# Minima and exponentials ahead of late splits, value pages two mixing groups later, head squares in parts

**Profile.** One profiled execution on the slowest core, in us unless ns is written; L12 is line 12 of the kernel. 1 busy time (PEld: TensorE's weight loads), 2 busy tenths in 40 slices (PEclk: granted clock), 3 DMA queues, 4 the chain that ended last, 5 costly groups with the idle time before them and its releaser, 6 DMA issues.

```text
span 824.5 us, 13300 instructions; the slowest of 8 cores (817.9 to 824.5 us)
## 1 busy us (share of the span) xinstructions
PE 772.7 (94%) x5726; PEld 683.5 (83%) x5726; DVE 416.4 (51%) x510; ACT 345.4 (42%) x475; POOL 89.8 (11%) x58
## 2 busy tenths in 40 slices
PE   5999999999999999999899997979989998699995
PEld 5999999999999999999799984668878854366653
DVE  4432333333332333332875574554432759989996
ACT  5422222323222222222545354444452677678873
POOL 0000000000000000000525572200200014200000
PEclk9999999999999999999999999889998989899998
DMA  8423221223223223221432869755683899879970
GB/s 253 166 103 104 103 103 64 91 103 103 67 87 103 103 103 104 103 103 52 137 109 97 117 175 329 252 179 179 170 244 134 264 331 305 303 236 329 345 265 14
DMA packets 25802, 134.62 MB, mean 163 GB/s; under 512 B 4992, under 2 KB 6528, under 8 KB 11724
## 3 DMA queue, kind: packets, MB, share of 16 engines
q1 hardware_dynamic: 22576, 123.55, 45.4%
q0 software_dynamic: 2592, 9.18, 3.9%
q10 hardware_dynamic: 576, 1.05, 0.5%
HBM read 132.34 MB, written 1.43 MB: 162 GB/s over the span
## 4 chain that ended last, share of the span: by engine, by line
PE 83%; DVE 7%; DMA 6%; ACT 2%; issue 1%; POOL 0%; ACTq 0%; SPq 0%
PE ps L378 56%; PE ps L401 16%; PE ps L1464 3%; DVE w_lo L334 3%; DMA v_page<-in_cache_v,pages_i 3%; DMA w_raw<-in_gr 2%; ACT w_hi L331 1%; PE ps L1484 1%; PE ps L1487 1%; PE ps L1513 1%; DMA xT<-in_x 1%; PE ps L1445 1%; PE ps L1522 1%; PE ps L1436 1%; POOL v_page L1747 0%
## 5 line engine op out<-in xcount | busy, mean ns | idle before, releaser
L334 DVE TENSOR_TENSOR w_lo<-w_raw,w_hi 128x1024 fp32r<-128x1024 f32 x150 | 188.3, 1264 | 217.0 <-ACT w_hi L331 216.8
L331 ACT CAST w_hi<-w_raw 128x1024 fp32r<-128x1024 f32 x152 | 158.3, 1047 | 162.6 <-PE ps L378 114.8
L378 PE MATMUL ps<-xh,w_hi 128*128 128x258 f32 (+1 forms) x896 | 184.6, 288 | 10.9 <-DVE w_lo L909 8.5
L378 PE MATMUL ps<-xl,w_hi 128*128 128x258 f32 (+1 forms) x896 | 182.8, 286 | 0.0
L378 PE MATMUL ps<-xh,w_lo 128*128 128x258 f32 (+1 forms) x896 | 182.6, 285 | 0.0
L378 PEld LDWEIGHTS ps<-xh,w_hi 128*128 128x128 f32 x896 | 140.6, 192 | 11.3 <-DVE xl L906 8.5
L378 PEld LDWEIGHTS ps<-xl,w_hi 128*128 128x128 f32 x896 | 141.4, 192 | 0.0
L378 PEld LDWEIGHTS ps<-xh,w_lo 128*128 128x128 f32 x896 | 140.6, 191 | 0.0
L334 DVE TENSOR_TENSOR w_lo<-w_late,w_hi 128x1024 fp32r<-128x1024 f32 x62 | 76.1, 1249 | 12.1 <-ACT w_hi L331 12.0
L331 ACT CAST w_hi<-w_late 128x1024 fp32r<-128x1024 f32 x66 | 68.4, 1048 | 20.1 <-PE ps L401 15.4
L378 PE MATMUL ps<-hh,w_hi 128*128 128x258 f32 x352 | 71.1, 283 | 0.0
(11 more groups left out here) (284 smaller groups left out, 968.9 us busy)
## 6 DMA issues: line engine op xcount, KB each, us to landing
w_raw<-in_up SPq DMA_DIRECT2D x29, 1024.0 KB, 5.3
w_raw<-in_down SPq DMA_DIRECT2D x15, 1024.0 KB, 4.9
w_late<-in_up SPq DMA_DIRECT2D x13, 1024.0 KB, 7.5
w_late<-in_down SPq DMA_DIRECT2D x8, 1024.0 KB, 11.6
w_raw<-in_ka SPq DMA_DIRECT2D x4, 1024.0 KB, 4.9
w_raw<-in_qa SPq DMA_DIRECT2D x4, 1024.0 KB, 4.9
w_raw<-in_gr SPq DMA_DIRECT2D x4, 1024.0 KB, 14.2
w_raw<-in_ga SPq DMA_DIRECT2D x4, 1024.0 KB, 6.5
```

Of the source, the lines that this page charges most:

```text
L331: nc.scalar.copy(high, raw).then_inc(hi_split, 1)
L334: nc.vector.tensor_tensor(low, raw, high.bitcast(F32), ALU.subtract).then_inc(lo_split, 1)
L378: mm = nc.tensor.matmul(ps[:, bank + half, 0:c.stop - c.start], a, m[:, c], start=first and pas == 0, stop=last and pas == 2)
```

**Starting point.**

| what | value |
|---|---|
| median of 3 runs | 825.82 us (824.42 to 828.52) |
| profiled execution | 826.58 us |
| its span, slowest core | 824.5 us (cores 817.9 to 824.5 us) |
| PE, DVE, ACT busy | 94%, 51%, 42% of the span |
| PE, share of the chain that ended last | 83% |
| DVE, DMA, ACT, share of that chain | 7%, 6%, 2% |

**Computes.**

```python
qa, ka, va, qr, kr, vr, gr, ga, gb = jnp.split(x @ w_in, IN_OFFSETS, axis=-1)
# A: differential attention, 8 heads, two maps each
s = jnp.einsum('bqhmd,bkhmd->bhmqk', q, k) * (DA_HEAD_DIM ** -0.5)
s = jnp.where(causal, s + bias[:, None], -jnp.inf)
p = jax.nn.softmax(s, axis=-1)
a = p[:, :, 0] - lam * p[:, :, 1]
o = jnp.einsum('bhqk,bkhd->bqhd', a, v)      # samples: k and v from 8 pages of cache and the 4 new rows
oa = rms_norm(o) * subln_g * (1.0 - lam_init)
# B: retention, 4 heads
o_r = scores(qr, kr) @ vr + qr @ state
ob = rms_norm(o_r) * silu(gr)
m = sigmoid(ga) * (oa @ w_pa) + sigmoid(gb) * (ob @ w_pb)
```

**Patch.** VectorE and ScalarE take the first two heads' minima and exponentials before they split the pieces up to `qr + 3` plus four. Gate 8 stands ahead of the first mixing group. The projection `va_pair(3)` and the groups 8 and 9 stand ahead of `value_rows(4..7)`; before, the pages came ahead of all three. The squares for the head norms are made in parts of 3, 3 and 2 with splits of pieces of `vr` between them, and VectorE splits two pieces of `vr` ahead of the scaling of the heads.

```diff
--- before.py
+++ after.py
@@ -699,7 +699,6 @@
             split.ahead(FIRST["qr"] + 1)
             done(act, FIRST["qr"] + 3)
             nc.scalar.copy(qr_row[0:NQ], ps[0:NQ, 6, :]).then_inc(q_kept, 1)
-            split.ahead(FIRST["qr"] + 3)
 
 
             def exp(h):
@@ -745,6 +744,7 @@
 
             exp(0)
             exp(1)
+            split.ahead(FIRST["qr"] + 3)
             upto_gate(0)
             act.wait_ge(q_turned, 2)
             nc.scalar.copy(qrT[:], ps[:, 7, :].rearrange("p (h c) -> p h c", c=P)[:, :, 0:NQ]).then_inc(q_built, 1)
@@ -759,6 +759,7 @@
                     nc.scalar.activation(p_dec[0:ROWS], p_dec[0:ROWS], ACT.Exp, bias=dec_min[0:ROWS], scale=-1.0,
                                          accum_out=dec_sum[0:ROWS]).then_inc(d_exped, 1)
                     keep_gate(0)
+            upto_gate(8)
             z_hi(0)
             upto_gate(9)
             act.wait_ge(d_pT, 1)
@@ -800,29 +801,39 @@
             upto_va(7)
             keep_o(3)
 
-            def head_deviations(i, row, heads, cols):
+            def head_squares(row, heads, cols, first, last):
 
                 n = D // heads
-                for h in range(heads):
+                for h in range(first, last):
                     c = slice(n * h, n * h + n)
                     sq = nc.scalar.activation(square[0:NQ, c], row[0:NQ, c], ACT.Square, accum_out=ss[0:NQ, cols][:, h:h + 1])
-                sq.then_inc(hn_squared, 1)
+                return sq
+
+            def head_deviations(i, row, heads, cols, first=0):
+
+                n = D // heads
+                head_squares(row, heads, cols, first, heads).then_inc(hn_squared, 1)
                 act.wait_ge(hn_squared, i + 1)
                 nc.scalar.activation(sd[0:NQ, cols], ss[0:NQ, cols], ACT.Sqrt, bias=eps[0:NQ], scale=1.0 / n).then_inc(hn_sd, 1)
 
             z_hi(8)
+            z_hi(9)
             act.wait_ge(d_valued, 1)
             for j in range(GROUPS):
                 keep = nc.scalar.copy(o_row[OWN:NQ, 2 * DV * j:2 * DV * j + 2 * DV], ps[GROUP * j:GROUP * j + TDEC, 4, 0:2 * DV])
             keep.then_inc(d_kept, 1)
-            for n in range(9, 12):
+            for n in range(10, 12):
                 z_hi(n)
             nc.scalar.copy(zr_parts[0][:, :, :, OWN:NQ], x1_hi[:, :, OWN:NQ].unsqueeze(2).broadcast_to([P, KD, HR, TDEC])
                            ).then_inc(z_new, 1)
             act.wait_ge(d_kept, 1)
             act.wait_ge(o_kept, HA)
             upto_gate(17)
-            head_deviations(0, o_row, HA, slice(0, HA))
+            head_squares(o_row, HA, slice(0, HA), 0, 3)
+            split.ahead(FIRST["vr"])
+            head_squares(o_row, HA, slice(0, HA), 3, 6)
+            split.ahead(FIRST["vr"] + 1)
+            head_deviations(0, o_row, HA, slice(0, HA), 6)
             split.ahead(FIRST["vr"] + 3)
             done(act, FIRST["vr"] + 3)
             nc.scalar.copy(or_row[0:OWN, 0:512], ps[0:OWN, 2, :]).then_inc(vr_kept, 1)
@@ -1043,7 +1054,7 @@
             nc.vector.tensor_tensor(kr_new[0:TDEC].rearrange("p (h c) -> p h c", c=RK),
                                     ps[0:TDEC, 5, :].rearrange("p (h c) -> p h c", c=RK),
                                     kdec_s[0:TDEC].unsqueeze(2).broadcast_to([TDEC, HR, RK]), ALU.mult).then_inc(st_rows, 1)
-            split.ahead(FIRST["qr"] + 3)
+            split.ahead(FIRST["qr"] + 1)
 
 
             def low(h):
@@ -1103,8 +1114,9 @@
             low(0)
             low(1)
             coefficients(0)
+            split.ahead(FIRST["qr"] + 3)
+            coefficients(1)
             upto_gate(0)
-            coefficients(1)
             upto_gate(1)
             for h in range(4):
                 aT_low(h)
@@ -1133,8 +1145,9 @@
                     steps.mark(nc.vector.reciprocal(dec_rec[0:ROWS], dec_sum[0:ROWS]))
                     steps.wait()
                     nc.vector.tensor_scalar(dec_coef[0:ROWS], dec_base[0:ROWS], dec_rec[0:ROWS], None, ALU.mult).then_inc(d_coef, 1)
+            coefficients(5)
+            upto_gate(8)
             z_lo(0)
-            coefficients(5)
             upto_gate(9)
             z_lo(1)
             upto_gate(11)
@@ -1576,9 +1590,9 @@
                 if h < 3:
                     gate(2 * h + 2)
                     gate(2 * h + 3)
+            gate(8)
             pe.wait_ge(d_low, 1)
             mix(0)
-            gate(8)
             gate(9)
             n = HA * TDEC
             pe.wait_ge(d_coef, 1)
@@ -1611,10 +1625,11 @@
                 mix(4 + h)
                 r_scores(h)
             va_pair(2)
+            va_pair(3)
+            mix(8)
+            mix(9)
             for g in range(4, PAGES):
                 value_rows(g)
-            va_pair(3)
-            mix(8)
             pe.wait_ge(v_kept, HA // 2)
             for odd in range(2):
                 for j in range(GROUPS):
```

**Effect.** The kernel now needs 1.0% less time.

| what | before | after |
|---|---|---|
| median | 825.96 us (10 runs) | 817.29 us (10 runs) |
| ratio after to before | | 0.9896 (95% interval 0.988 to 0.9911) |
| profiled execution | 826.58 us | 815.88 us |
| its span, slowest core | 824.5 us (cores 817.9 to 824.5) | 813.9 us (cores 807.9 to 813.9) |
| PE, share of the chain that ended last | 83% | 85% |

The ratio is worth 8.6 us, and 817.29 us lies 1.3 us above the forecast of 816. The last two experiments ran while some cores had a lower granted clock (0.92 to 0.96 with the edits, 0.80 to 0.96 without), so their ratios are wide, and they are read from their traces and from the cores that had 0.97 or more.

The account below looks back on a forecast made before the run. TensorE was taken to set the end of the changed stretch, so its waits count: 2.8 + 0.9 + 5.0 + 2 + 1 = 11.7 us, less about 2, gave 816 us, range 811.5 to 821.

Parts of the forecast that it names:

- the late value pages: Late value pages: 5.0 us of waits and about 2 us of slow matmuls go, behind some 13 us of other work.
- the 2.8 us at the first turn of weights: First weights turn: coefficients come about 4.6 us sooner, so the whole 2.8 us wait goes and nothing is given back.
- Gate 8 in the hole: First mixing group's 3.8 us wait for low weights: gate 8 fills it, limited by banks freed at 543.9 us; 0.9 us.
- Squares in parts: Wait of 1.8 us for a vr piece: two pieces come ahead of the head scaling, the next two behind; 1 us.
- The discount: About 2 us taken off the sum, because page waits differ between cores and earlier loads compete with the gathers.

Follow-up runs that it names:

- The last two experiments: Changed kernel with the qrT copy ahead of the late splits: 823.92 us, ratio 0.9979; kernel before with va_pair(3) alone ahead of value_rows(4..7): 829.27 us, ratio 1.0.

**Why the prediction was right in its total and wrong in one step.**

**The main cause: the late value pages.** The kernel before waited for gathered value pages, 4.0 us on the mean of the eight cores (2.3 to 6.1), and ran its next matmuls at a granted clock of 0.5. With 11.5 us of ready work ahead of them both are gone: the stretch from the first value page to the first retention output fell from 53.1 to 46.9 us. With this move alone the kernel takes 818.01 us against 825.37 (ratio 0.9913, or 7.2 us of the 8.6 in all); with it alone undone 822.80 us. The prediction gave 5.0 us of wait and 2 of slow matmuls, from core 0, one of the cores that wait longest; the mean was 4.0 + 2.2 us. The mechanism held. The 13 us that it put ahead of the pages were measured on matmuls that were partly slow; at the full clock they take 11.5, and 5.8 us of work ahead of the pages were enough in the profiled execution that had them.

**The step that failed: that the 2.8 us at the first turn of weights stay.** With minima and exponentials ahead of the late splits, the prediction took out the wait of 2.8 us for coefficients and said that nothing is given back, because the gates of the delayed pieces stand far behind. The first turn did come 3.2 us sooner after the first scores. But the prediction looked only at the two pieces that the change moves. TensorE next needs qrT, the turned queries of the retention. ScalarE makes that copy behind the cast of the following piece, and the cast starts when its load from gr lands, at 517.2 and 517.3 us on core 0 before and after, with the DMA engines busy throughout (share 0.97 to 1.04 from 495 to 520 us). So TensorE waited 4.5 us there on core 0 (2.8 to 5.1 on the eight cores, none before), and on core 0 the key pages behind the wait ran slow, 3.63 us for 64 matmuls. With the minima moved alone the kernel took 824.89 us, ratio 1.0005, and the stretch from the first scores up to the copy to gr_row shrank by 0.9 us; in the full change by 0.6. With the copy to qrT put ahead of the splits the same stretch lost another 2.7 us, and the mean span of the cores another 2.9 (809.0 us against 811.9), though the load landed no sooner. So it was order, not bandwidth. The Trainium skill, "PSUM — Partial Sum Buffer", section "Engine vs sequencer instructions", says that ScalarE's queue is strictly first in, first out. The trace agrees: on core 0 TensorE had made the input of the copy by 510.8 us, and the copy, 0.38 us long, ran at 518.2 us, behind a cast that had waited 3.4 us for its load.

**Gate 8 in the hole.** Gate 8 was put ahead of the first mixing group, for a forecast 0.9 us, bounded by the banks that the copy to gr_row frees. Between that copy and the turn of the samples' weights 1.5 us were saved on the mean (9.7 to 8.2). TensorE waits 3.0 us for gr_row in place of 3.8 us for the low weights, so the 0.9 us were right for the wait. The prediction did not count the slow matmuls behind it: before, six cores ran 6.8 us at a granted clock of 0.5 there and took 9.7 to 10.0 us, and two ran 3.4 us and took 9.1; in the full change all eight run 3.4 us and take 8.1 to 8.3. No run moved gate 8 by itself.

**Squares in parts.** The head squares were cut in parts with splits of vr between them, for a forecast 1 us. Alone, the outputs of the retention shrank by 1.9 us and the stretch behind them grew by 0.9, where the wait for the low parts of the attention output grew from 0.5 to 1.1 us on the mean of the cores; the whole program's ratio, 0.9994, can't be told from 1. On top of the page move the outputs gain only 0.7 us (13.2 to 12.5) and the stretch behind loses 0.8 (64.2 to 65.0): nothing is left. The wait was there, but most of its price was slow matmuls, and those were gone with the page move alone.

**The total.** 11.7 us less 2 for what might be lost gave 816 us, and 817.29 was measured. The discount was meant for page waits that differ between cores and for loads that compete with the gathers. The first was real, 0.8 us (7.0 forecast, 6.2 measured). Of the second nothing showed: no core waits for a value page after the change. The larger loss was at qrT, 2.2 of the 2.8 us, and gate 8 brought 0.6 us that were not counted. So that the total stands close is in part luck. That the gain lasts to the end was right: from the last turn of x2 to the last matmul it takes 92.4 and 92.7 us.

**What to carry to other kernels.**

When work is moved ahead of a wait, follow the waiting engine to the next thing that it needs, and ask what stands ahead of that on the engine that makes it; here a copy of 0.38 us behind a cast that waited for a load ate a gain of 3 us. A wait for gathered data in the middle of dense matmuls can cost more than its length, by the slow matmuls behind it, and one ready block of 5.8 us ahead of it took both away. Parts that each cure the slow matmuls of the same stretch don't add up, so measure them on top of one another. Take waits from all the cores, and the gain from many executions: page waits ran from 2.3 to 6.1 us among the cores of one execution.

**What the runs showed of the hardware.**

- On core 0, before and after, each wait of TensorE of 3 us or more between 510 and 640 us was followed by matmuls of 0.41 us in place of 0.28: behind the value pages (a granted clock of 0.75 between 620 and 630 us while PE was busy all of it), and behind gr_row in the changed kernel as well, where moving the gate left a wait of 3.0 us. 0.28 us belongs to the level of 2.4 GHz, 0.41 to that of 1.2 GHz. The Trainium skill, "TensorE: Matmul & The Clock Gate", section "HAM oscillation — how this bites in real kernels", describes a kernel whose waits for DMA make each next burst of matmuls start cold. The trace agrees: 2.2 us of the 6.2 saved between the first value page and the first retention output were of this kind.
- Shorter waits went either way. The same wait of 1.8 us for a piece of vr was followed by slow matmuls on six of eight cores in the kernel before, and on none with the page move alone. Page waits of 2.3 us were followed by slow matmuls on core 5 of the kernel before, and by none on core 2 of the kernel with the minima moved alone. What tells these cases apart is open.
- The chain before lists the landing of value pages at 3% of the span. The gathers of the late pages landed 21.7 us after their issue before (median of four, core 0) and 22.1 us after, beside other loads (DMA share 0.97 to 1.06 from 590 to 600 us). The change did not make the pages land sooner, it put work ahead of them. Right behind the wait the DMA share was 0.08, since by the program the stream of weights waits for TensorE to free its slots.
